# Three fused model blocks on one core: reordered expert rounds, and tokens fetched by indirect transfers in place of gather products

### What does this kernel compute?

```python
logits = jnp.einsum('nd,de->ne', xt, router_w)
top_val, top_idx = lax.top_k(logits, 2)
gates = jax.nn.softmax(top_val, axis=-1)
...  # tokens sorted by expert into rows of blocks
def expert_block(args):
    xb, e = args
    return (jax.nn.silu(xb @ w1[e]) * (xb @ w3[e])) @ w2[e]
...  # each token: the sum over its experts of gate * row
# the first layer of block 2 and block 3 have a dense gated layer:
def swiglu(x, w1, w3, w2): return (jax.nn.silu(x @ w1) * (x @ w3)) @ w2
```

### What does the change do?

In an expert's round, TensorE turns the second hidden tile after five eighths of the first up product instead of behind it, and ScalarE and VectorE make the parts of the second hidden tile before they work on the next activation. The first round of each loop is taken out of the loop, so that its first down product starts the banks, and the products of zeros are gone, in the experts and in the dense layers (where the order of a round stays). ScalarE's queue stores the normalized tokens to DRAM as soon as they are made. The first expert's tokens are gathered by products as before; for the seven others GpSimd makes the 0/1 matrices, TensorE multiplies them with the token numbers, VectorE copies the result as indices, and GpSimd issues an indirect transfer per expert that fetches 128 rows of 4 KB; TensorE turns these with eight transposes.

```diff
-    def up(f, c, i=0):
+    def up(f, c, i=0, turned=None):
         wait_split(T, flow, c, i)
         for kt in range(KT):
+            if kt == 5 and turned is not None:
+                turn(turned, i)
             ins = times(T, ps[:, 4 + f, 0:CW], x(kt), weights(k, c, kt * CW, CW), kt == 0, kt == KT - 1)
         ins.then_inc(flow.used, 1)
...
-    def down(f, c, i):
+    def down(f, c, i, start=False, stop=False):
         T.e.wait_ge(flow.act_low, i * 2 + (22 * u + f + 1))
         for half in range(2):
             ins = times(T, y(half), (high[:, f, 0:P], low[:, f, 0:P]), weights(k, c, f * D + half * 512, 512),
-                        False, False, skip_group_check=True)
+                        start and f == 0, stop and f == 1, skip_group_check=True)
         return ins
+
+    def turn_round(i, start=False):
+        turn(0, i)
+        up(0, c0 + 2, i, 1)
+        wait_split(T, flow, c0 + 3, i)
+        down(0, c0 + 3, i, start)
+        down(1, c0 + 3, i, start).then_inc(flow.used, 1)
+        up(1, c0 + 4, i)
 
     up(0, c0)
     between(0)
     up(1, c0 + 1)
-    with k.nc.Fori(0, FG - 1, engines=(ENG.PE,)) as i:
-        turn(0, i)
-        up(0, c0 + 2, i)
-        turn(1, i)
-        wait_split(T, flow, c0 + 3, i)
-        down(0, c0 + 3, i)
-        down(1, c0 + 3, i).then_inc(flow.used, 1)
-        up(1, c0 + 4, i)
+    between(2)
+    turn_round(0, True)
+    with k.nc.Fori(1, FG - 1, engines=(ENG.PE,)) as i:
+        turn_round(i)
     turn(0, FG - 1)
     turn(1, FG - 1)
     between(1)
     wait_split(T, flow, c0 + 3 * FG - 1)
     down(0, c0 + 3 * FG - 1, FG - 1)
-    return down(1, c0 + 3 * FG - 1, FG - 1)
+    return down(1, c0 + 3 * FG - 1, FG - 1, False, True)
...
@@ -723,8 +731,8 @@
     with k.nc.Fori(0, FG - 1, engines=(ENG.Activation,)) as i:
         parts(0, i)
         split(A, k, flow, c0 + 2 + AHEAD, i)
+        parts(1, i)
         activate(0, c0 + 2, i, i + 1)
-        parts(1, i)
         split(A, k, flow, c0 + 3 + AHEAD, i)
         split(A, k, flow, c0 + 4 + AHEAD, i)
...
     activate(1, 0)
+    between(2)
     with k.nc.Fori(0, FG - 1, engines=(ENG.DVE,)) as i:
         parts(0, i)
         split(V, k, flow, c0 + 2 + AHEAD, i)
+        parts(1, i)
         activate(0, i + 1)
-        parts(1, i)
         split(V, k, flow, c0 + 3 + AHEAD, i)
         split(V, k, flow, c0 + 4 + AHEAD, i)
         activate(1, i + 1)
...
-def open_bank(T, k, b):
-    zero, zeros = zero_row(k)
-    return T.e.matmul(k.ps[:, b, :], zero, zeros, start=True, stop=False, skip_group_check=True)
...
+    A.e.wait_ge(*A.told(s["expd"]))
+    A.e.dma_start(k.token_rows.rearrange("(t p) d -> p t d", p=P), k.mix[:, :, :]).then_inc(s["tokens_stored"], 16)
...
+    def indices(first):
+
+        T.e.wait_ge(*T.next(k.s["all_chosen"]))
+        for e in range(first, NEXP):
+            for t in range(NT):
+                ins = T.e.matmul(ps[:, 3, e:e + 1], m.chosen[:, e * NT + t, :], k.const("tokens")[:, t:t + 1],
+                                 start=(t == 0), stop=(t == NT - 1))
+        T.tell(ins, flow.product)
+
+    def turn_rows(e, bank, n):
+        if n == 0:
+            sem = k.rows_gathered[e % 2]
+            T.e.wait_ge(*T.next(sem, 16))
+        for kt in range(4 * n, 4 * n + 4):
+            ins = T.e.transpose(ps[:, bank, (kt % 4) * P:(kt % 4 + 1) * P], k.mix[:, e % 2, kt * P:(kt + 1) * P],
+                                k.const("ident"))
+        T.tell(ins, flow.product)
+
+    if T.again:
+        indices(0)
+        turn_rows(0, 2, 0)
+        turn_rows(0, 3, 1)
+    else:
+        T.e.wait_ge(*T.next(flow.chosen))
+        gather(2, 0)
+        gather(3, 1)
     more = None
     if read is not None:
         T.e.wait_ge(*T.next(k.s["routed"]))
         more = read()
-    T.e.wait_ge(k.s["zero_made"], 1)
     for e in range(NEXP):
         u = e % 2
         T.e.wait_ge(*T.next(flow.part_low, 2))
         if e >= 2:
             T.e.wait_ge(flow.kept, kept + e - 1)
-        for b in range(2):
-            open_bank(T, k, 2 * u + b)
 
         def between(n):
             if n == 0 and e:
                 T.e.wait_ge(flow.kept, kept + e)
-            if e == NEXP - 1:
+            late = e == 0 and not T.again
+            if n == 2:
+                if late:
+                    indices(1)
+            elif e == NEXP - 1:
                 turn_weighted(n)
-                return
-            if n == 0:
-                T.e.wait_ge(*T.next(flow.chosen))
-            gather(2 - 2 * u + n, n)
+            elif not late:
+                turn_rows(e + 1, 2 - 2 * u + n, n)
+            elif n == 1:
+                turn_rows(e + 1, 2, 0)
+                turn_rows(e + 1, 3, 1)
...
+    def indices(count, first):
+        V.e.wait_ge(flow.product, product + count)
+        V.tell(V.e.tensor_copy(m.index[:, first:NEXP], ps[:, 3, first:NEXP]), k.s["indices_made"])
+
+    if V.again:
+        indices(1, 0)
+    else:
+        choose(0)
...
+def gathers_pool(G, k, turn):
+
+
+    m, flow, r = Moe(k), k.main, Route(k)
+    place, first = (r.place, r.place2)[turn], 1 - turn
+    for e in range(first, NEXP):
+        for t in range(NT):
+            ins = G.e.tensor_scalar(m.chosen[:, e * NT + t, :], m.slots, place[:, t, e:e + 1], None, ALU.is_equal)
+    G.tell(ins, k.s["all_chosen"])
+    G.e.wait_ge(k.s["tokens_stored"], 16)
+    G.e.wait_ge(*G.next(k.s["indices_made"]))
+    for e in range(first, NEXP):
+        if e >= first + 2:
+            G.e.wait_ge(flow.product, turn * (3 * NEXP + 3) + 3 + 2 * (e - 2))
+        G.e.indirect_dma_start(k.mix[:, e % 2, :], None, k.token_rows,
+                               bass.IndirectOffsetOnAxis(ap=m.index[:, e:e + 1], axis=0)).then_inc(
+                                   k.rows_gathered[e % 2], 16)
+
+
+def experts_pool(G, k):
+    G.e.wait_ge(*G.next(k.s["routed"]))
+    more = overflow(k, ENG.Pool)
+    gathers_pool(G, k, 0)
+    with k.nc.If(more > 0):
+        G.e.wait_ge(k.main.moe_added, 4)
+        gathers_pool(G, k, 1)
```

More of the change, by code:

```diff
@@ L60 @@
     ("causal3", P + META + KEYS3), ("cos16", 48), ("sin16", 48), ("cos32", 96), ("sin32", 96), ("experts", NEXP),
-    ("upto", P), ("slots", SLOTS))
+    ("upto", P), ("slots", SLOTS), ("tokens", NT))
 COLS, N_COLS = layout(
@@ L127 @@
 SIGNALS = (
[L128 to L137, removed]
+    "added all_chosen angled angles_made bias_loaded bias_made centred chosen_made cleared conv_high conv_low "
+    "conv_made conv_z copied counted diagonal diff down_high down_loaded down_made down_ready down_split ends "
+    "evac expd exped exps ffn_added ffn_made final_done final_loaded gained gated gated_mm gla_done gla_made "
+    "gla_scored half_made heads_a heads_turned heads_v idx_added idx_made index_roped indices_made kd_made "
+    "ke_made kept ki_copied ki_turned kr_copied kr_turned kv_added left line_stored logged masked masked_l "
+    "meta_parts meta_turned mixed mla_roped normed ones_set out_stored outed p_loaded params parts_high parts_low "
+    "plain pool_roped probs_turned prod prod_out qk_roped reduced relu_made root route_made routed router_loaded "
+    "rows_stored0 rows_stored1 scale_spread scaled scored small_made small_out soft spatial_done spatial_loaded "
+    "spread squared states summed tokens_stored topped turned var_made var_sq weighed wsn_ready x_first x_last "
+    "xs_act xs_dve z_made z_scaled").split()
 class Kernel:
@@ L166, in __init__ @@
         self.small = buf("small", [P, 256])
-        self.nought = buf("nought", [1, 8], F32R)
         self.both_gains = self.small[:, 224:240]
@@ L171, in __init__ @@
         self.bias_rows = nc.dram_tensor("bias_rows", [P, 2 * 8 * BIAS], F32).ap()
+        self.token_rows = nc.dram_tensor("token_rows", [SEQ, D], F32).ap()
         self.n_chunks = args["stream"].shape[0]
@@ L174, in __init__ @@
         self.main = Flow(nc, "chunk")
+        self.rows_gathered = [nc.alloc_semaphore(f"rows_gathered{u}") for u in range(2)]
         self.s = {name: nc.alloc_semaphore(name) for name in SIGNALS}
@@ L833, in up, with sums, down @@
         ins.then_inc(flow.used, 1)
-    def sums(f, t, half, c, stop=False):
+    def sums(f, t, half, c, start=False, stop=False):
         return times(T, k.ps[:, 2 * t + half, :], tuple(part[:, f, t * P:(t + 1) * P] for part in acts),
-                     weights(k, c, f * D + half * 512, 512), False, stop, skip_group_check=True)
-    def down(f, c, i):
+                     weights(k, c, f * D + half * 512, 512), start, stop, skip_group_check=True)
+    def down(f, c, i, start):
         T.e.wait_ge(flow.act_low, i * 2 + (22 * u + f + 1))
@@ L842, in down, with turn_round @@
             for half in range(2):
-                ins = sums(f, t, half, c)
+                ins = sums(f, t, half, c, start and f == 0)
         return ins
+    def turn_round(i, start=False):
+        T.e.wait_ge(flow.acted, i * 2 + (22 * u + 1))
+        up(0, c0 + 2, i)
+        wait_split(T, flow, c0 + 3, i)
+        down(0, c0 + 3, i, start)
```

(61 more changed lines are left out.)

### What did one profiled run look like?

How to read it: one execution, slowest core, us unless ns; L and a number is a source line. 1 busy time by engine, 2 the same in 40 slices (tenths; PEclk the granted TensorE clock), 3 DMA queues, 4 the chain that set the end, 5 groups by cost and what they waited for, 6 DMA issues and landing times.

```text
span 2030.9 us, 38286 instructions
## 1 busy us (share of the span) xinstructions
PE 1922.8 (95%) x13291; PEld 1735.0 (85%) x13291; DVE 1424.9 (70%) x2216; ACT 1223.4 (60%) x2065; POOL 49.7 (2%) x85
## 2 busy tenths in 40 slices
PE   8989889899999989999999999999999898999997
PEld 7869789799989878888988888888888787779996
DVE  5555565765556768888888888888888666555555
ACT  6536455454456567777777777777777565445443
POOL 2000000000000000000000000000000022100000
PEclk9979989999999989999999999999999998899999
DMA  8416233455546549898989898999989342125552
GB/s 298 165 61 214 95 126 124 151 166 186 186 153 212 159 154 354 311 347 307 346 310 353 304 347 317 346 328 322 341 292 353 125 149 77 53 92 168 186 185 84
DMA packets 128276, 449.12 MB, mean 221 GB/s; under 512 B 15054, under 2 KB 20078, under 8 KB 127936
## 3 DMA queue, kind: packets, MB, share of 16 engines
q1 hardware_dynamic: 119920, 435.74, 62.4%
q10 hardware_dynamic: 8272, 12.25, 1.9%
HBM read 446.86 MB, written 4.22 MB: 222 GB/s over the span
## 4 chain that ended last, share of the span: by engine, by line
PE 68%; DVE 12%; ACT 8%; issue 8%; DMA 4%; ACTq 0%; DVEq 0%; SPq 0%
PE ps L274 20%; PE ps L275 19%; PE ps L276 19%; DVE low L259 5%; ACT high L250 5%; DMA ring<-in_stream 4%; PE ps L1146 2%; PE ps L1129 2%; DVE work L745 1%; PE ps L2728 1%; PE ps L1050 1%; DVE xT_low L2867 1%; DVE xT_low L340 1%; DVE smallT_low L750 1%; PE ps L1157 1%
## 5 line engine op out<-in xcount | busy, mean ns | idle before, releaser
L259 DVE TENSOR_TENSOR low<-ring,high 128x1024 fp32r<-128x1024 f32 x828 | 980.6, 1222 | 268.6 <-ACT high L250 264.7
L250 ACT CAST high<-ring 128x1024 fp32r<-128x1024 f32 x828 | 834.9, 1051 | 176.2 <-PE ps L276 158.9
L274 PE MATMUL ps<-high,xT_high 128*128 128x256 f32 (+1 forms) x2552 | 760.9, 298 | 27.9 <-DVE xT_low L340 15.2
L275 PE MATMUL ps<-low,xT_high 128*128 128x256 f32 (+1 forms) x2552 | 743.6, 291 | 0.0
L276 PE MATMUL ps<-high,xT_low 128*128 128x256 f32 (+1 forms) x2552 | 741.0, 290 | 0.0
L274 PEld LDWEIGHTS ps<-high,xT_high 128*128 128x128 f32 x2552 | 483.1, 189 | 48.8 <-issue 15.8
L275 PEld LDWEIGHTS ps<-low,xT_high 128*128 128x128 f32 x2552 | 484.6, 190 | 10.9
L276 PEld LDWEIGHTS ps<-high,xT_low 128*128 128x128 f32 x2552 | 483.0, 189 | 9.4
L274 PE MATMUL ps<-high,smallT_high 128*128 128x512 f32 (+2 forms) x582 | 242.2, 416 | 13.8 <-DVE smallT_low L750 5.3
L276 PE MATMUL ps<-high,smallT_low 128*128 128x512 f32 (+2 forms) x582 | 226.0, 388 | 0.0
L275 PE MATMUL ps<-low,smallT_high 128*128 128x512 f32 (+2 forms) x582 | 225.8, 388 | 0.0
(11 more groups left out here) (351 smaller groups left out, 1509.9 us busy)
## 6 DMA issues: line engine op xcount, KB each, us to landing
ring<-in_stream SPq DMA_DIRECT2D x828, 512.0 KB, 5.5
bias_rows<-bias_line ACTq DMA_DIRECT2D x2, 1536.0 KB, 14.9
wide<-in_wide_rows ACTq DMA_DIRECT2D x5, 512.0 KB, 5.7
work<-bias_rows ACTq DMA_DIRECT2D x2, 1024.0 KB, 12.1
h<-in_x SPq DMA_DIRECT2D x2, 512.0 KB, 4.7
work<-bias_rows ACTq DMA_DIRECT2D x2, 512.0 KB, 6.9
consts<-in_consts ACTq DMA_DIRECT2D x1, 869.0 KB
work<-in_p ACTq DMA_DIRECT2D x2, 256.0 KB, 3.4
```

The source lines that it names most:

```text
L250: A.e.copy(k.high[:, slot, cols], k.ring[:, slot, cols]).then_inc(flow.high_made, 1)
L259: V.e.tensor_tensor(k.low[:, slot, cols], k.ring[:, slot, cols], k.high[:, slot, cols].bitcast(F32), ALU.subtract).then_inc(flow.split, 1)
L274: T.e.matmul(out, x[0], w[0], start=start, stop=False, **more)
L275: T.e.matmul(out, x[0], w[1], start=False, stop=False, **more)
```

### What were the times without the change?

| | |
|---|---|
| time, median of 3 runs | 2030.05 us (2025.09 to 2031.04) |
| the profiled execution's own time | 2032.89 us |
| its span | 2030.9 us |
| TensorE products busy | 1922.8 us (95%) |
| VectorE busy | 1424.9 us (70%) |
| ScalarE busy | 1223.4 us (60%) |
| GpSimd busy | 49.7 us (2%) |
| moved by DMA | 449.12 MB, mean 221 GB/s |
| 1000 to 1101 us, in the experts | TensorE 99.19, VectorE 86.49, ScalarE 74.41 us busy; DMA share 0.93, 330 GB/s |

### What happened to the run time?

Change in run time: -1.3%.

The changed kernel takes 2002.78 us (2001.04 to 2004.56, 4 runs), the kernel before 2029.88 us (2025.09 to 2031.04, 4 runs, in the same comparison): a ratio of 0.9869, 95% interval 0.9852 to 0.9887, or 27.1 us less. The forecast was 2005 us, 1993 to 2024 us.

The account below looks back on a forecast made before the run. The prediction took TensorE to be the limit in the expert stage. Its terms, 16 (rounds) + 7 (gather) + 4 and 1.5 (zero products) - 2.5 (indices), made 26 us less: 2005 us, range 1993 to 2024 us.

Parts of the forecast that it names:

- 2.5 for the indices: Expert stage, TensorE: fourteen new products for the indices, 0.12 to 0.2 us each, 2 to 3 us added, counted as 2.5.
- the first share: Expert rounds: multiply out of the pacing loop and second tile turned earlier, 0.2 us a round, 16 us less.
- the two others: Banks started without zero products, 5.5 us less; tokens fetched by indirect transfers, 7 less 2.5 us for the indices.
- The rounds: Expert rounds: taking the 0.20 us multiply out of the loop ahead of the second down product saves 16 us.
- the factor of 80: Expert rounds: 0.2 us saved in each of 8 x 10 rounds, 16 us in all.
- The early turn: TensorE in expert rounds: second hidden tile turned earlier, listed beside the multiply, with no size of its own.
- The gather: Token gather of one expert: 16 products in 1.95 us become eight transposes in about 0.95 us; 7 us for seven experts.
- The row fetch's side work: Token store, index copy, GpSimd's comparisons and row transfers run beside 97 us of other work per expert; none should end a wait.
- the net term of 4.5 us: Token fetch for seven experts: 7 us saved on the gather, less 2.5 us for the index products.
- The zero products: Products opening two banks, 0.67 us per expert, partly hidden: 4 us less for eight experts, 1.5 us for two dense layers.
- The DMA as a limit: Expert stage: row fetches delay weight chunks 3 to 4 us at seven borders, rounds win nothing, 2042 us; slower: 0.07.

### Why was the prediction right in its sum, and which of its terms failed?

The main cause of the 27 us lies in the experts' stage, where TensorE sets the pace: it waits less there for VectorE, and works less. 22.6 us of the gain lie in that stage by the two traces (853.8 to 831.2 us). By the timed runs there are three parts. From the kernel before (2029.3 us) the reordered rounds took off 11.5 us, the banks started without products of zeros 7.6 us more, and the fetch of the tokens by indirect transfers another 7.4 us. These are steps of one chain of kernels, so their sum of 26.5 us is the measured gain by construction and no second proof of it; the intervals make each uncertain by some 4 to 7 us. The forecast had 16, 5.5 and 4.5 us (7 less 2.5 for the indices), 26 us. That the total was met was partly luck: the first share was 4.5 us too high, the two others 2.1 and 2.9 us too low.

- **The rounds: mechanism right, size too large.** The forecast named a loop from one up product over two VectorE splits, a multiply and a subtraction to the next down and up product, and priced the multiply in it at 0.2 us a round, 16 us over 80 rounds. The traces show 9.02 and 8.82 us for the median round. With the new order on ScalarE and VectorE alone, put into the kernel before, it took 2017.54 us against 2029.26 us; with TensorE's early turn as well 2017.81 us. So the multiply ahead of the subtraction was the cost. The term came out at 11.5 us in the kernel before, and at 13.7 us when the old order was put back into the changed one. The step that failed is the factor of 80: not all rounds are median ones. Over all 80 the traced time went from 730.8 to 720.0 us, 10.8 us, not the 16.4 us of 80 medians. The rest is in three places. The few rounds inside the experts that are over 0.3 us above the median (three before, four after) lost about 2.6 us more than before, most of it to weight chunks that came late; in the worst, ScalarE stood 1.92 us for its chunk and TensorE then 1.89 us for the second down product:

```profile
953.00 2.22 ACT L251 CAST high<-ring 128x1024 fp32r<-128x1024 f32 x2 [1.92 <-DMA ring<-in_stream]
```

```profile
956.74 0.50 PE L275 MATMUL ps<-high,smallT_high 128*128 128x512 f32 x1 [1.89 <-DVE smallT_low L758]
```

  The last expert's first round went from 13.37 to 14.37 us, mostly by the early turn (below). And the first expert's first round went from 9.36 to 10.27 us: just behind the index products, through which TensorE was busy without a gap, its granted clock was at the lower of its two levels (1.2 GHz) from 737.1 to 740.5 us, and a product of 256 columns took 0.21 us in place of 0.12 us. The row is the stretch's length, busy times, granted clock, DMA share and GB/s:

```profile
736.90:740.40 3.50, 3.50 (x19) 3.50 (x19) 2.45 (x4) 2.15 (x3) 2.08 (x2) 0.52 0.51 174
```

  The traces of all three kernels with index products have such a dip there, but one of the four without them has one near there too (at 732.8 us, with the order alone). So it is not shown that the index products bring it.

- **The early turn: a part of the mechanism that brought nothing.** The forecast listed the second tile's earlier turn beside the multiply. The times with and without it are 2017.81 and 2017.54 us. Where VectorE was late, in the last expert's first round, TensorE stood 3.97 us at the early turn and 2.90 us at the late one, about 1.1 us lost once.

- **The gather: the price was misread by half.** The forecast took "16 products in 1.95 us" for one expert's gather. They are 16 records of eight float32 products, one half of it. The whole holds TensorE for 2 x 1.70 = 3.4 us, the eight transposes for 2 x 0.35 = 0.7 us: 2.7 us less per expert, 19 us for seven, not 7 us.

- **The row fetch's side work "should end no wait": this failed, and it hid the misreading.** With the gather put back as products the changed kernel took 2010.18 us, so the fetch brought 7.4 us of those 19. Two things stand between. Making the indices holds TensorE for 3.05 us, once, which was forecast (2.5 us). And a usual border between experts fell by 1.35 us, not 2.7: with a shorter gather TensorE reaches the next expert's first product before its tokens' low parts are made, and stands 1.48 us for them, where it stood 0.14 us before. That stop is not the transfers' fault: it comes from the order of ScalarE's and VectorE's programs, where a weight chunk's split (2.00 and 2.36 us) stands ahead of the token parts. With the token parts ahead of that split the stop was gone, a border took 10.61 us where it was 12.35, and the kernel 1995.13 us. Two errors, too small a saving and no new wait, went against each other, and so the net term of 4.5 us was off by only 2.9.

- **The zero products: right, on the low side.** The forecast priced them at 0.67 us per expert and counted 4 us for eight, as some would be hidden; without them a usual border was 0.65 us shorter, so next to nothing was hidden. In all 7.6 us came between the medians of the kernels with and without them, where 5.5 us was forecast; where the 2 us above that lie was not resolved.

- **The DMA as a limit: rightly given a small chance.** Rounds of 8.82 us were fed. The seven fetches landed after 6.5 us (median), 85 to 103 us ahead of their use. Had the DMA been the limit, the old order would have cost less in the changed kernel than in the old one; it cost 13.7 us against 11.5 us. It may be the next one, but no run tests that. The waits for weight chunks were 10.1 us in the kernel before, 22.1 us in the changed one and 37.3 us with the token parts first; but they were also 27.0 us with the new order alone, so they do not simply follow the kernel's time.

### What carries over to other kernels?

Divide the records of a group by the products in the program before pricing it: a float32 product is two records here, and a group of 16 was half of what it seemed. When work is taken off the engine that sets the pace, look at what it needs next and at where that stands in the other engines' programs; here half of a saved 2.7 us turned into a wait until the small, urgent parts went ahead of a split that was less urgent. In a loop over several engines, put first what the pacing engine waits for: two VectorE instructions of 0.28 us each, exchanged together with their partners on ScalarE, gave 11.7 us of 2029. When a saving per round is multiplied by the number of rounds, look at the rounds that are not like the median.

### What did the runs show of the hardware?

A transpose of 128 x 128 float32 held TensorE for 0.09 us in a row of four, a product of the same size for 0.21 us, and a product of the same weights with one column for about as much: 14 index products, 28 records, held it from 733.77 to 736.82 us, 0.22 us each. A product's cost there was not its one column. An indirect transfer of 128 rows of 4 KB took GpSimd 0.93 us to issue (1.18 us the first) and landed after 6.5 us (4.7 to 6.9), amid weight loads that keep the DMA at a share of 0.93 to 0.95 in the experts' stage. GpSimd's 14 comparisons of 128 x 128 took 9.96 us in a row, 13 of them 0.60 us each and one 2.43 us, where VectorE's took 0.28 us in the kernel before.
